# Laying x transposed out by tile, splitting its first tile in halves, and moving setup work and the second tile's projection around the first rotation

### What is the reference?

```python
def _rmsnorm(x, g):
    y = xf * lax.rsqrt(jnp.mean(xf * xf, axis=-1, keepdims=True) + EPS)
    return (y * g.astype(jnp.float32)).astype(x.dtype)
...
def _diff_core(q, k, v, lam, q_pos, k_pos):
    s = jnp.einsum('bqhd,bkhd->bhqk', q, k, preferred_element_type=jnp.float32) * (A_HEAD_DIM ** -0.5)
    p = _masked_softmax(s, q_pos, k_pos).reshape(b, A_HEADS, 2, sq, -1)
    a = p[:, :, 0] - lam * p[:, :, 1]
    return jnp.einsum('bhqk,bkhe->bqhe', a.astype(v.dtype), v)
...
            h = _rmsnorm(x, norm_a[l])
            q, k, v, g = jnp.split(h @ w_in_a[l], [A_QK, 2 * A_QK, 2 * A_QK + A_WIDTH], axis=-1)
            q = _rope(q.reshape(b, s, 2 * A_HEADS, A_HEAD_DIM), pos)
            k = _rope(k.reshape(b, s, 2 * A_HEADS, A_HEAD_DIM), pos)
            lam = jnp.exp(jnp.sum(lq[0] * lq[1])) - jnp.exp(jnp.sum(lq[2] * lq[3])) + lam_init
            o = _attend(fn, q, pos)
            o = _rmsnorm(o, subln_a[l]) * (1.0 - lam_init)
            o = o.reshape(b, s, A_WIDTH) * jax.nn.silu(g)
            x = x + o @ w_out_a[l]
```

### What was edited?

The host stores the transposed x tile by tile, so that a tile's partition is one run of 4 KB in place of eight of 512 bytes. The first tile is loaded in two halves of four slices, and each half is split by itself, the second one behind the first weight item. The gain `ga` is loaded ahead of x. The seven loads of `cs` for the later tiles become one. On TensorE slices 4 to 7 of tile 1 stand ahead of the first `turn_qk`. ScalarE squares x two tiles ahead no longer in step 0, but one tile ahead from step 1 on. The exponentials of lambda, the rest of the lambda and gain setup and the masks move from in front of step 0 to its end, on ScalarE and VectorE.

```diff
@@ -192,6 +192,7 @@
         inv_done, ratio_done, a_ready = sem("a_inv_done"), sem("a_ratio_done"), sem("a_a_ready")
         a_turned, aT_copied, pv_done = sem("a_a_turned"), sem("a_aT_copied"), sem("a_pv_done")
         squared, cchain, coef_ready, og_ready = sem("a_squared"), sem("a_cchain"), sem("a_coef_ready"), sem("a_og_ready")
+        x0_loaded = sem("a_x0_loaded")
         xT_loaded, xin_loaded = ([sem(f"a_{n}_loaded{j}") for j in range(2)] for n in ("xT", "xin"))
         x_hi, x_lo, xsquared, xms, r_ready, cs_ready = (sem(f"a_{n}") for n in
                                                         ("x_hi", "x_lo", "xsquared", "xms", "r_ready", "cs_ready"))
@@ -239,8 +240,13 @@
 
             def load_xT(p):
                 at = rows(p)
-                wait(sp, x_lo, p - 1)
-                sp.dma_start(xraw[:, p % 2, :, :], dram["xT"][:, at].rearrange("(k p) n -> p k n", p=P)).then_inc(xT_loaded[p % 2], 16)
+                wait(sp, x_lo, p if p >= 2 else 0)
+                sp.dma_start(xraw[:, p % 2, :, :], dram["xT"][at, :].rearrange("p (k n) -> p k n", k=KC)).then_inc(xT_loaded[p % 2], 16)
+
+            def load_first_xT():
+                for half, loaded in enumerate((xT_loaded[0], x0_loaded)):
+                    sp.dma_start(xraw[:, 0, 4 * half:4 * half + 4, :], dram["xT"][rows(0), 512 * half:512 * half + 512]
+                                 .rearrange("p (k n) -> p k n", k=4)).then_inc(loaded, 16)
 
             def load_xin(p):
                 wait(sp, xsquared, p - 1)
@@ -253,8 +259,8 @@
                              .rearrange("p (b n) -> p b n", b=STREAMS)).then_inc(vc_loaded, 16)
 
             def prologue():
-                load_xT(0)
                 sp.dma_start(ga[:], dram["norm_a"]).then_inc(ga_loaded, 16)
+                load_first_xT()
                 sp.dma_start(consts["small"][:], dram["small"]).then_inc(ga_loaded, 16)
                 for n in range(4):
                     load_item(n)
@@ -264,8 +270,8 @@
                 sp.dma_start(ident, dram["ident"]).then_inc(turn_loaded, 16)
                 for n in range(4, KC):
                     load_item(n)
-                for p, t in enumerate(role.tiles[1:], 1):
-                    sp.dma_start(cs[:, p, :], dram["cs"][:, t * 96:(t + 1) * 96]).then_inc(cs_loaded, 16)
+                t = role.tiles[1]
+                sp.dma_start(cs[:, 1:N, :], dram["cs"][:, t * 96:(t + N - 1) * 96].rearrange("p (t n) -> p t n", n=96)).then_inc(cs_loaded, 16)
                 load_xin(1)
                 sp.dma_start(sub[:], dram["subln"]).then_inc(small_loaded, 16)
                 sp.dma_start(lam4, dram["lam"].rearrange("p (a n) -> p a n", a=2)).then_inc(small_loaded, 16)
@@ -312,8 +318,10 @@
         def _(pe):
             def project(c, part):
                 for kc in part:
-                    if c < N and kc == 0:
-                        pe.wait_ge(x_lo, c + 1)
+                    if c == 0 and kc in (0, 4):
+                        pe.wait_ge(x_lo, 1 + kc // 4)
+                    elif c < N and kc == 0:
+                        pe.wait_ge(x_lo, c + 2)
                     if c % N == 0:
                         pe.wait_ge(w_split, ITEMS * (c // N) + kc + 1)
                     tok = (slice(None), kc, slice((c % N) * P, (c % N + 1) * P))
@@ -393,7 +401,7 @@
                     project(1, range(0, 4))
                     first = 4
                 elif c == 1:
-                    first = 4
+                    project(1, range(4, KC))
                 elif proj:
                     wait(pe, proj_free, c - 1)
                     project(c, range(0, first))
@@ -401,7 +409,7 @@
                     turn_qk(c - 1)
 
                 cut = KC - 1 if mid and tile_of(c - 1) == SAMPLE else KC
-                if proj:
+                if proj and c != 1:
                     project(c, range(first, cut))
                 if late:
                     turn_a(c - 2, 0)
@@ -409,7 +417,7 @@
                     scores(c - 1, 0)
                 if late and tile_of(c - 2) != SAMPLE:
                     turn_a(c - 2, 1)
-                if proj and cut < KC:
+                if proj and c != 1 and cut < KC:
                     project(c, range(cut, KC))
                 if mid and tile_of(c - 1) != SAMPLE:
                     scores(c - 1, 1)
@@ -442,14 +450,19 @@
                 act.wait_ge(xT_loaded[p % 2], 16 * (p // 2 + 1))
                 act.activation(xTh[:, :, p * P:(p + 1) * P], xraw[:, p % 2, :, :], ACT.Copy).then_inc(x_hi, 1)
 
+            def split_first_x(half):
+                act.wait_ge((xT_loaded[0], x0_loaded)[half], 16)
+                part = slice(4 * half, 4 * half + 4)
+                act.activation(xTh[:, part, 0:P], xraw[:, 0, part, :], ACT.Copy).then_inc(x_hi, 1)
+
             def square_x(p):
                 act.wait_ge(xin_loaded[p % 2], 16 * (p // 2 + 1))
                 act.activation(xin[:, p % 2, :], xin[:, p % 2, :], ACT.Square, accum_out=ssx[:, p:p + 1]).then_inc(xsquared, 1)
 
             def prepare(c, proj):
 
-                if c + 2 < N:
-                    square_x(c + 2)
+                if c >= 1 and c + 1 < N:
+                    square_x(c + 1)
                 if proj:
                     wait(act, proj_done, N * (c // N))
                     for n in items_in(c):
@@ -518,19 +531,22 @@
                     prepare(c, proj)
                 if mid:
                     exps(c - 1, 1)
-
-            split_x(0)
+                if c == 0:
+                    act.wait_ge(lam_step, 2)
+                    for j in range(2):
+                        act.activation(lams[:, 2 + j:3 + j], lams[:, j:j + 1], ACT.Exp).then_inc(lam_exp, 1)
+
+            split_first_x(0)
             act.wait_ge(ga_loaded, 32)
             for n in range(ITEMS):
                 split_item(n)
+                if n == 0:
+                    split_first_x(1)
                 if n == 3:
                     split_x(1)
                     square_x(0)
                 if n == KC - 1:
                     square_x(1)
-            act.wait_ge(lam_step, 2)
-            for j in range(2):
-                act.activation(lams[:, 2 + j:3 + j], lams[:, j:j + 1], ACT.Exp).then_inc(lam_exp, 1)
             run_steps(step)
 
         @block.vector
@@ -550,16 +566,21 @@
                     dve.tensor_tensor(low, raw[other, n % 4, :], f32(low), ALU.subtract).then_inc(w_split, 1)
 
             def split_x(p):
-                dve.wait_ge(x_hi, p + 1)
+                dve.wait_ge(x_hi, p + 2)
                 dve.tensor_tensor(xTl[:, :, p * P:(p + 1) * P], xraw[:, p % 2, :, :], f32(xTh[:, :, p * P:(p + 1) * P]),
                                   ALU.subtract).then_inc(x_lo, 1)
+
+            def split_first_x(half):
+                dve.wait_ge(x_hi, half + 1)
+                part = slice(4 * half, 4 * half + 4)
+                dve.tensor_tensor(xTl[:, part, 0:P], xraw[:, 0, part, :], f32(xTh[:, part, 0:P]), ALU.subtract).then_inc(x_lo, 1)
 
             def scale_rotation(p):
 
                 if p == 0:
                     dve.wait_ge(turn_loaded, 32)
                 else:
-                    dve.wait_ge(cs_loaded, 16 * (N - 1))
+                    dve.wait_ge(cs_loaded, 16)
                 dve.wait_ge(r_ready, p + 1)
                 dve.tensor_scalar(cs[:, p, :], cs[:, p, :], r[:, p:p + 1], None, ALU.mult).then_inc(cs_ready, 1)
 
@@ -577,6 +598,17 @@
                 dve.tensor_scalar(neglam[:], neglam[:], -LAM_INIT, None, ALU.add).then_inc(lam_step, 1)
                 dve.wait_ge(lam_step, 4)
                 dve.tensor_scalar(sub[:], sub[:], 0.5 * (1.0 - LAM_INIT), None, ALU.mult).then_inc(setup, 1)
+
+            def prepare_masks():
+
+                dve.wait_ge(masks_loaded, 32)
+                own_mask = P if role.shared else 0
+                dve.tensor_copy(consts["mask_q"][:, 0:2 * P], masks[:, 0:2 * P])
+                dve.tensor_copy(consts["mask_q"][:, 2 * P:3 * P].rearrange("p (c n) -> p c n", c=role.copies),
+                                masks[:, own_mask:own_mask + role.rows].unsqueeze(1).to_broadcast([P, role.copies, role.rows]))
+                dve.tensor_copy(consts["mask_k"][:, 0:MASK_K], masks[:, 2 * P:]).then_inc(masks_ready, 1)
+                for mp, (_, other) in enumerate(halves):
+                    dve.tensor_scalar(ql[other, mp, :], ident[other, :], 0.0, None, ALU.mult)
 
             def maximum(m, mp):
                 t = tile_of(m)
@@ -644,24 +676,20 @@
                 if proj and role.sample:
                     for n in items_in(c):
                         split_item(n)
-
-            split_x(0)
+                if c == 0:
+                    prepare_gains()
+                    prepare_masks()
+
+            split_first_x(0)
             dve.wait_ge(ga_loaded, 32)
             for n in range(ITEMS):
                 split_item(n)
+                if n == 0:
+                    split_first_x(1)
                 if n == 3:
                     split_x(1)
```

(23 more changed lines are left out.)

### What does the profiler show before the change?

How to read it: one execution, slowest core, us unless ns; L and a number is a source line. 1 busy time by engine, 2 the same in 40 slices (tenths; PEclk the granted TensorE clock), 3 DMA queues, 4 the chain that set the end, 5 groups by cost and what they waited for, 6 DMA issues and landing times. The chain is left out here.

```text
span 861.0 us, 12770 instructions; the slowest of 8 cores (710.6 to 861.0 us)
## 1 busy us (share of the span) xinstructions
PE 781.0 (91%) x4132; PEld 632.7 (73%) x4132; DVE 490.6 (57%) x1121; ACT 454.3 (53%) x1299; POOL 256.5 (30%) x530
## 2 busy tenths in 40 slices
PE   3799999999999999999999999995699997797875
PEld 2568888888888888888888888874588886764652
DVE  3578657656766666675765675663334332456513
ACT  4577655656656656666565655663333232347422
POOL 0254344344334343444434433432000000220000
PEclk9899999999999999999999999997699998898798
DMA  7762111111111112111111111110822313646400
GB/s 196 224 160 64 46 35 47 38 37 42 44 40 46 35 35 47 36 49 30 48 38 44 34 52 33 47 23 10 223 83 88 113 48 85 203 125 174 144 10 31
DMA packets 55355, 62.54 MB, mean 73 GB/s; under 512 B 7088, under 2 KB 39728, under 8 KB 55280
## 3 DMA queue, kind: packets, MB, share of 16 engines
q1 hardware_dynamic: 55280, 61.65, 25.9%
HBM read 55.57 MB, written 6.06 MB: 72 GB/s over the span
## 5 line engine op out<-in xcount | busy, mean ns | idle before, releaser
L111 PE MATMUL core_a_pj<-core_wide_h,core_a_xTh 128*128 128x512 f32 x512 | 215.8, 422 | 14.5 <-DVE core_wide_l L544 12.6
L112 PE MATMUL core_a_pj<-core_wide_l,core_a_xTh 128*128 128x512 f32 x512 | 204.3, 399 | 0.0
L113 PE MATMUL core_a_pj<-core_wide_h,core_a_xTl 128*128 128x512 f32 x512 | 204.3, 399 | 0.0
L479 ACT ACTIVATE core_a_p<-core_a_sc,core_a_nmax 128x256 f32<-128x256 f32 (+7 forms) x128 | 94.1, 738 | 55.1 <-DVE core_a_nmax L585 54.5
L111 PEld LDWEIGHTS core_a_pj<-core_wide_h,core_a_xTh 128*128 128x128 f32 x512 | 97.8, 191 | 32.8 <-issue 12.5
L113 PEld LDWEIGHTS core_a_pj<-core_wide_h,core_a_xTl 128*128 128x128 f32 x512 | 97.5, 190 | 24.1
L112 PEld LDWEIGHTS core_a_pj<-core_wide_l,core_a_xTh 128*128 128x128 f32 x512 | 98.0, 191 | 17.9
L465 ACT ACTIVATE core_a_aT<-core_a_tr 128x512 f32<-128x512 f32 (+2 forms) x96 | 47.1, 491 | 119.4 <-PE core_a_tr L371 119.2
L585 DVE TENSOR_REDUCE core_a_nmax<-core_a_sc 128x1 f32<-128x256 f32 (+7 forms) x128 | 93.5, 752 | 8.9 <-PE core_a_sc L355 7.6
L686 POOL TENSOR_TENSOR core_a_roped<-core_a_xcos,core_a_xsin 128x128 f32<-128x128 f32 x128 | 82.7, 665 | 44.5 <-DVE core_a_xsin L632 44.5
L386 PE MATMUL core_a_o<-core_a_v,core_a_aT 128*128 128x128 f32 x576 | 76.5, 279 | 0.6 <-ACT core_a_aT L465 0.6
(11 more groups left out here) (192 smaller groups left out, 1444.5 us busy)
## 6 DMA issues: line engine op xcount, KB each, us to landing
core_a_raw<-in_w_in_a SPq DMA_DIRECT2D x64, 256.0 KB, 2.9
core_p_raw<-in_w_b SPq DMA_DIRECT2D x24, 192.0 KB, 3.3
core_a_xraw<-in_xT SPq DMA_DIRECT2D x8, 512.0 KB, 7.4
core_oin<-in_x SPq DMA_DIRECT2D x8, 512.0 KB, 8.3
scratch_o<-core_a_og SPq DMA_DIRECT2D x64, 64.0 KB, 1.5
core_oin<-scratch_o SPq DMA_DIRECT2D x8, 512.0 KB, 5.9
core_oa_x<-in_x SPq DMA_DIRECT2D x8, 512.0 KB, 4.5
core_w_out_b<-in_w_out_b SPq DMA_DIRECT2D x2, 2048.0 KB, 19.5
```

The lines of the kernel that those rows point to most:

```text
L111: pe.matmul(out, stat[0], mov[0], start=first, stop=False)
L112: pe.matmul(out, stat[0], mov[1], start=False, stop=False)
L113: return pe.matmul(out, stat[1], mov[0], start=False, stop=last)
L479: act.activation(dst.rearrange("p (b n) -> p b n", b=len(ch)), sc[:, ch[0][0]:ch[0][0] + len(ch), 0:ch[0][2]], ACT.Exp, bias=nmax[:, mp:mp ...
```

### How fast was the old version?

| what | value |
|---|---|
| time, median of 3 | 859.58 us (858.87 to 860.66) |
| profiled execution | 862.67 us, span of its slowest core (6) 861.0 us |
| spans of cores 0 to 3 | 710.6, 720.7, 846.8, 816.6 us |
| spans of cores 4 to 7 | 857.9, 855.5, 861.0, 857.5 us |
| busy on core 6 | TensorE matmuls 91%, VectorE 57%, ScalarE 53%, GpSimd 30% |
| TensorE busy, slices of 21.5 us | tenths 3, 7, 9, then 9 up to the 28th slice |
| 16 DMA engines, the same slices | tenths 7, 7, 6, 2, 1, 1 |

### Faster or slower?

The kernel now needs 2.8% more time.

The kernel became slower: 884.85 us against 860.66 us, a ratio of 1.0277 with a 95% interval of 1.0257 to 1.0297. The prediction was 855.4 us. Some executions of every kernel here run at a lower granted clock on some cores and take some per cent longer; all ratios leave these out.

The account below looks back on a forecast made before the run. The prediction took TensorE, busy nearly without a break in the head loop, as the bound. From 859.6 us it took 1.7 us for start and loads and 2.5 us for the rotation: about 855.4 us, range 852.2 to 858.4.

Parts of the forecast that it names:

- Nothing changes behind the first 36 us; the loop is only pulled forward: Head loop: TensorE is busy nearly without a break, so the change only shortens the first 36 us.
- a wait of ScalarE in step 0 that would go away: Step 0: the squaring that waited 4.49 us for its load leaves; the next weight item may hold ScalarE instead.
- the ways to no gain: ScalarE still waits in step 0, first scores come no sooner: 859 us, or 861 if later squaring delays next tiles' factors.
- the 2 us between 859 and 861: Next tiles: added time if the later squaring also delays their factors, 861 us in place of 859 us.
- The loads land sooner, worth 1.5 to 2 us: Start: longer runs land x and weights sooner, about 1 us, and end or halve TensorE's 1.9 us wait.
- where 1 us had been expected: Start: longer runs should land x and the weights behind it sooner, for about 1 us.
- Filling the 3.6 us wait ahead of the rotated tile with twelve matmuls: TensorE before the rotated tile: second tile's matmuls fill the wait; about 5 us leave the stretch behind, 2.5 us kept.
- The setup work is in VectorE's way for about 2 us: Behind the transpose: lambda and mask work, about 2 us, is in VectorE's way while TensorE idles for the split.
- the 5 us: Stretch behind the rotation: about 5 us leave it by filling the wait, of which 2.5 us are kept.
- The clock falls in the new wait and slows the next twelve matmuls, for some 2 us: Behind the transpose: TensorE idles until the split, the clock falls there, costing the next twelve matmuls some 2 us.

### Why was the prediction wrong?

The main cause: of the change's parts, the one that was read in the main as a gain made the loss. ScalarE squares the rows of x for the norm, and this squaring was moved from two tiles ahead to one. GpSimd computes the next tile's norm factor from it and stands with the output coefficient behind that. So in steps 3 to 6 of head 0 the coefficient, VectorE's low parts of the next queries and keys, and TensorE's transposes of the attention weights wait, one behind the other, for a squaring that now comes late in the same step. TensorE waits 16.2 us for these transposes in four pieces, against 1.6 us before, and in the 4 us behind each piece the granted clock is 0.50 to 0.63 where it had been 1.00. With the squaring alone put back the changed kernel took 863.05 us in place of 884.85 us; with the squaring alone moved the old kernel took 881.8 us; and with the late squaring kept but GpSimd's coefficient done ahead of the factor the changed kernel took 862.54 us. The last one shows that it is the order on GpSimd that hands the delay on.

Point by point:

1. *Nothing changes behind the first 36 us; the loop is only pulled forward.* This is the step that failed. The first scores did come at the old time (34.6 to 36.0 us on the four slowest cores, against 34.7 to 36.4 us), and then the loop itself stretched: on one of these cores (7), 65.1 us from the first to the sixth tile's weight transposes in place of 42.8 us. The squaring was read only as a wait of ScalarE in step 0 that would go away; who reads its result, and in what order that engine does its work, was not asked. The late squaring was named among the ways to no gain, at 861 us, as a delay of the next tiles' factors. The late factors by themselves cost nothing that could be measured (862.54 us with the coefficient ahead of them); what stood behind them on GpSimd did, about 21 us in place of the 2 us between 859 and 861. The rest of that way to no gain came true: ScalarE still waited for a load in step 0, 5.50 us for the next weight item on the slowest core, and the first scores did not come sooner.
2. *The loads land sooner, worth 1.5 to 2 us.* The direction was right, the size too small, and the place another. With only the layout, the halves and the loads of the change the kernel took 857.51 us, 0.9954 of the time before (0.9938 to 0.9970), about 4 us less. In the first 30 us that kernel moved 7.4 to 7.7 MB on each of cores 4 to 7, the kernel before 6.4 to 6.7 MB. TensorE's first matmul, where 1 us had been expected, moved little (10.6 to 11.7 us, against 11.1 to 12.6 us). The gain shows in step 0 of ScalarE: the squaring whose load holds it starts at 27.0 us in place of 31.1 us, and the weight item follows at 28.0 us in place of 32.1 us (core 6 of both). Which of the layout, the halves and the loads brings it was not separated.
3. *Filling the 3.6 us wait ahead of the rotated tile with twelve matmuls is worth 5 us, of which 2.5 us come through.* It was worth nothing that could be measured: with the squaring put back the kernel took 1.0029 of the time before with the new order of TensorE and 1.0030 with the old one. The wait was only the first part of a longer one. The scores need ScalarE's and VectorE's parts of the turned tile, and those stand behind a load, a weight item and the setup work; on core 7 TensorE waited 8.9 us there with the first wait filled, and 2.1 + 7.6 us with it open.
4. *The setup work is in VectorE's way for about 2 us.* It was seen but taken as one of several small debts inside the 5 us. It was a loss of its own and larger: moved back ahead of step 0, with the squaring and TensorE's order put back too, the kernel took 857.51 us in place of 862.22 us, 4.7 us less. There it runs in time in which VectorE waits; at the end of step 0 its 2.6 us stand between the weight item and the low parts for the first scores, and ScalarE waits 1.99 us in it. Of the 4.7 us, 2.7 us are in place at the first scores, and 2.0 us come in the matmuls behind them, at a granted clock of 0.69 against 1.00 on core 6.
5. *The clock falls in the new wait and slows the next twelve matmuls, for some 2 us.* This held: in the changed kernel the granted clock is 0.50 from 30 to 40 us, and from the first scores to the first transposes of weights it takes 9.1 us in place of 7.3 us (mean of cores 4 to 7). The Trainium skill, page "TensorE: Matmul & The Clock Gate", section "What's actually happening", says that "the default state is throttled, and activity releases the throttle". The trace agrees: 0.50 in the matmuls behind the 9.6 us wait, and 1.00 from 44 to 48 us, when TensorE had worked without a break since 35.5 us.

The account from the ratios, in us of about 861: the layout and loads save 4.0, the setup's place costs 4.7, TensorE's order nothing, the squaring 21.4. That is 22 of the 24 us measured. The missing 1.8 us are the distance between two timings of one kernel, the changed one with squaring and order put back: 1.0030 (1.0010 to 1.0050) and 1.0009 (0.9997 to 1.0021), whose intervals overlap.

### What carries over to other kernels?

When work that produces an input is moved later, look at the engine that consumes it and at everything that stands behind that consumer in its program: in an engine that works in order a small side result (here a norm factor of one column, wanted only a step later) holds up the main chain if it is done first. Reordering the consumer can then do as well as restoring the producer: 862.54 against 863.05 us here. And before a wait of the bounding engine is filled, find what ends the next one. If another engine's chain sets the time at which both are over, the filling gives nothing, while setup work put into that chain can cost more than its own length (4.7 us for 2.6 us here).

### What did the runs show of the hardware?

Four waits of TensorE of 4.86, 3.79, 3.77 and 3.79 us in the changed kernel, each in a different step and 14 us apart, were each followed by a lower granted clock: 0.50, 0.50, 0.63 and 0.57 in the 4 us behind them, and 1.00 again before the next wait and, behind the last one, from 104.5 us on. In the kernel before, where no wait in this stretch was over 0.8 us but one of 1.4 us, it stayed at 1.00. On core 7, from the first to the sixth tile's weight transposes, that made 8.1 us of slower matmuls beside 14.1 us more of waiting, more than half on top that a count of idle time alone doesn't show.
